# A two-layer hybrid model on one core: the experts' gather in two rounded products

## What was changed

The normed rows are split once into a high and a low fp32r part (`xn_r`, in the tiles that the router's input used), the high one by ScalarE once the router's product is done, the low one by VectorE just ahead of the experts. The 0/1 matrix is written as fp32r. Each of the gather's 16 float32 products becomes two fp32r products of 128 columns, high part and low part, into the same PSUM block. TensorE waits for the low part ahead of the first gather.

```diff
--- before.py
+++ after.py
@@ -216,6 +216,8 @@
         hid = [tile(1)[:, 0:W], tile(1)[:, W:]]
         hgT = (4, 5, 1)
         y_tok, select, selectT = tile(6), tile(7)[:, 0:NB * CAP], tile(7)[:, 256:256 + SEQ]
+        select_r = rtile(7)[:, 0:NB * CAP]
+        xn_r = (27, 8, 2)
         FFN_EARLY = 13
 
         def halves(where):
@@ -584,8 +586,10 @@
                 pe.wait_ge(sem("select_ready"), n + 1)
                 for kt in range(KT):
                     for b in range(NB):
-                        last = mm(pb(2, 2)[:, kt * CAP:(kt + 1) * CAP], xn[:, b, kt * P:(kt + 1) * P],
-                                  select[:, b * CAP:(b + 1) * CAP], b == 0, b == 1)
+                        q = slice(b * D + kt * P, b * D + (kt + 1) * P)
+                        for i, part in enumerate(halves(xn_r)):
+                            last = mm(pb(2, 2)[:, kt * CAP:(kt + 1) * CAP], part[:, q],
+                                      select_r[:, b * CAP:(b + 1) * CAP], b == 0 and i == 0, b == 1 and i == 1)
                 last.then_inc(sem("gathered"), 1)
 
             def scatter(n, m):
@@ -604,6 +608,8 @@
 
 
                 n0 = done // N_EXP * (N_EXP + 1)
+                if not done:
+                    pe.wait_ge(sem("xn_lo"), 1)
                 gather(n0)
                 with pe.Fori(0, N_EXP) as e:
                     def beside(g):
@@ -1183,6 +1189,8 @@
                             ffn(DENSE_GROUPS, 0, NB, [0, 0])
                         else:
                             small_out(DEPTH)
+                            act.wait_ge(sem("router_done"), 1)
+                            copy(halves(xn_r)[0], xn.rearrange("p b d -> p (b d)")).then_inc(sem("xn_hi"), 1)
                             act.wait_ge(sem("top_diff"), 1)
                             f(top[:, 11, 0:2], top[:, 10, 0:2], ACT.Exp).then_inc(sem("top_exp"), 1)
                             uses = [(DENSE_GROUPS + 1) // 2, DENSE_GROUPS // 2]
@@ -1343,7 +1351,7 @@
                 def choose(e):
 
                     for b in range(NB):
-                        last = v.tensor_scalar(select[:, b * CAP:(b + 1) * CAP], c("iota"), column(ranks, b, e), None,
+                        last = v.tensor_scalar(select_r[:, b * CAP:(b + 1) * CAP], c("iota"), column(ranks, b, e), None,
                                                ALU.is_equal)
                     last.then_inc(sem("select_ready"), 1)
 
@@ -1647,6 +1655,8 @@
                         v.tensor_scalar(overflow[:, :], top[:, 16, 0:1], float(CAP), None, ALU.is_gt) \
                             .then_inc(sem("overflow_known"), 1)
                         dve.wait_ge(sem("overflow_known"), 1)
+                        dve.wait_ge(sem("xn_hi"), 1)
+                        low(xn_r, slice(0, NB * D), xn.rearrange("p b d -> p (b d)")).then_inc(sem("xn_lo"), 1)
                         experts(DENSE_GROUPS, 0, 0)
                         with dve.If(dve.value_load(overflow[0:1, 0:1], min_val=0, max_val=1) > 0):
                             experts(DENSE_GROUPS + EXP_GROUPS * N_EXP, N_EXP, 1)
```

## The computation

```python
def moe_swiglu(h, w_router, w_gate, w_up, w_down):
    t = h.reshape(b * s, d)                       # 256 x 1024, the normed rows
    logits = (t @ w_router).astype(jnp.float32)
    top_val, top_idx = lax.top_k(logits, TOP_K)   # 2 of 8
    top_w = jax.nn.softmax(top_val, axis=-1)
    combine = jnp.sum(one_hot(top_idx, 8) * top_w[..., None], axis=1)
    y = jnp.zeros_like(t)
    for e in range(N_EXPERTS):                    # gate and up 1024 x 3584, down 3584 x 1024
        y = y + combine[:, e:e + 1] * swiglu(t, w_gate[e], w_up[e], w_down[e])
    return y.reshape(b, s, d)
```

## The kernel as it stood

| | before |
|---|---|
| median of 3 runs | 2326.66 us (2326.4 to 2328.73) |
| span of the profiled execution | 2325.2 us |
| its TensorE busy | 2032.1 us, 87% |
| its VectorE busy | 1541.7 us, 66% |
| its ScalarE busy | 1215.9 us, 52% |
| HBM read | 502.04 MB, 216 GB/s over the span |

### One profiled run, no edit

How to read it: one execution, slowest core, us unless ns; L and a number is a source line. 1 busy time by engine, 2 the same in 40 slices (tenths; PEclk the granted TensorE clock), 3 DMA queues, 4 the chain that set the end, 5 groups by cost and what they waited for, 6 DMA issues and landing times.

```text
span 2325.2 us, 28516 instructions
## 1 busy us (share of the span) xinstructions
PE 2032.1 (87%) x10946; PEld 1740.4 (75%) x10946; DVE 1541.7 (66%) x1333; ACT 1215.9 (52%) x1167; POOL 18.8 (1%) x19
## 2 busy tenths in 40 slices
PE   4979886969997989885976999999999999999997
PEld 4778885867886878785965777878787777878785
DVE  3856445534443856445635978888797978878786
ACT  3344243434332444242434777677676767767674
POOL 0000000000000000000000000000000000000000
PEclk9999997988998999998987999999999999999999
DMA  5434132536633433232534999999899999999894
GB/s 187 146 98 145 58 106 82 181 109 193 195 127 109 144 110 123 77 109 73 186 112 136 352 320 343 340 320 364 297 367 317 343 320 341 342 320 365 295 367 151
DMA packets 354316, 504.11 MB, mean 217 GB/s; under 512 B 16741, under 2 KB 269257, under 8 KB 354121
## 3 DMA queue, kind: packets, MB, share of 16 engines
q1 hardware_dynamic: 348176, 493.93, 63.4%
q10 hardware_dynamic: 6072, 9.22, 1.2%
HBM read 502.04 MB, written 1.05 MB: 216 GB/s over the span
## 4 chain that ended last, share of the span: by engine, by line
issue 49%; PE 37%; DVE 8%; ACT 5%; ACTq 1%; POOL 1%; DVEq 0%; POOLq 0%
PE psum L418 10%; PE psum L420 9%; PE psum L419 9%; PE psum L411 6%; DVE work L1213 3%; PE psum L414 2%; ACT work L872 2%; ACT work L875 1%; ACT work_r L875 1%; DVE work_r L1213 1%; DVE work L1228 1%; POOL pow_out L857 1%; ACTq L893 0%; DVE work L1269 0%; DVE work L1557 0%
## 5 line engine op out<-in xcount | busy, mean ns | idle before, releaser
L1213 DVE TENSOR_TENSOR work_r<-work,work_r 128x2048 fp32r<-128x2048 f32 (+1 forms) x569 | 1081.0, 1915 | 346.4 <-ACT work_r L875 337.0
L418 PE MATMUL psum<-work_r,work_r 128*128 128x512 f32 (+1 forms) x2920 | 1060.5, 363 | 81.5 <-DVE work_r L1213 53.0
L875 ACT ACTIVATE work_r<-work 128x2048 fp32r<-128x2048 f32 (+1 forms) x573 | 911.6, 1607 | 271.8 <-PE psum L420 233.0
L419 PE MATMUL psum<-work_r,work_r 128*128 128x512 f32 (+1 forms) x2920 | 1039.2, 356 | 0.0
L420 PE MATMUL psum<-work_r,work_r 128*128 128x512 f32 (+1 forms) x2920 | 1039.1, 356 | 0.0
L418 PEld LDWEIGHTS psum<-work_r,work_r 128*128 128x128 f32 x2920 | 561.4, 192 | 169.9 <-DVE work_r L1213 56.5
L420 PEld LDWEIGHTS psum<-work_r,work_r 128*128 128x128 f32 x2920 | 560.4, 192 | 76.8
L419 PEld LDWEIGHTS psum<-work_r,work_r 128*128 128x128 f32 x2920 | 562.0, 192 | 73.3 <-issue 1.9
L414 PE MATMUL psum<-const,work 128*128 128x128 f32 x666 | 122.1, 320 | 136.8 <-DVE work L1228 80.3
L411 PE MATMUL psum<-work 128*128 128x128 f32 (+4 forms) x1192 | 189.2, 321 | 46.7 <-ACT work L875 31.5
L414 PEld LDWEIGHTS psum<-const,work 128*128 128x128 f32 x666 | 99.8, 167 | 162.0 <-DVE work L1213 55.4
(11 more groups left out here) (121 smaller groups left out, 475.0 us busy)
## 6 DMA issues: line engine op xcount, KB each, us to landing
work<-in_w_gate_exp_dram SPq DMA_DIRECT2D x224, 512.0 KB, 4.9
work<-in_w_up_exp_dram SPq DMA_DIRECT2D x224, 512.0 KB, 6.0
work<-in_w_down_exp_dram SPq DMA_DIRECT2D x112, 1024.0 KB, 6.6
work<-in_w_in_dram SPq DMA_DIRECT2D x128, 512.0 KB, 4.6
work<-in_w_gate_dense_dram SPq DMA_DIRECT2D x22, 512.0 KB, 4.1
work<-in_w_up_dense_dram SPq DMA_DIRECT2D x22, 512.0 KB, 5.1
work<-in_w_down_dense_dram SPq DMA_DIRECT2D x11, 1024.0 KB, 5.0
work<-in_w_kv_x_dram SPq DMA_DIRECT2D x16, 512.0 KB, 4.9
```

Of the source, the lines that this page charges most:

```text
L418: nc.tensor.matmul(o, a[0], b[0], start=first, stop=False, skip_group_check=not check)
L419: nc.tensor.matmul(o, a[0], b[1], start=False, stop=False, skip_group_check=not check)
L875: return nc.scalar.activation(o, i, ACT.Copy)
L1213: return v.tensor_tensor(o, a, b, op)
```

## Expected

TensorE was taken to set the pace inside an expert, with slack at the gathers between experts. Only VectorE's subtraction at the entry added time, +2.3 us or 0.1%, giving 2329.0 us, range 2326.0 to 2345.5 us.

## Timing with the edit

About level: a run takes 0.15% more time than it did.

| | before | after |
|---|---|---|
| median of 18 runs each | 2327.21 us (2326.4 to 2329.2) | 2330.35 us (2329.45 to 2333.05) |
| ratio to before, 95% interval | | 1.0015 [1.0008, 1.0021] |
| profiled execution, its own time | | 2331.77 us |
| span / mean granted clock | 2325.2 us / 0.951 | 2330.0 us / 0.946 |

The kernel is 3.1 us slower by the medians, 0.13%, and 0.15% by the ratio. (Of the later kernels one had a slow run: with the float32 gather put back, one of 12 runs took 4107.56 us; its ratio leaves that run out, and its median without it is 2326.92 us.) The page of after: its busy times, the granted clock in 40 slices, and the groups of the gather's products (columns: busy us, mean ns of one, idle before).

A forecast was written before the change was run, and what follows sets the result against it.

The forecast's parts named there:

- The products' distance is set by the weight load: In the gather: the full weight load sets the distance, about 0.12 us, so 32 fp32r products stay near 3.7 us.
- ScalarE's copy is hidden: At the entry to the experts: ScalarE's copy takes 1.91 us where ScalarE idles 3.21 us, so it adds nothing.
- A gather between experts has about 0.9 us of slack behind it: Between experts: the last down product starts 0.93 us after the gather's end, held by VectorE; a shorter gather brings nothing.
- the last rival below: First gather: products at twice the rate give back about 3 us, time 2326 us; no chance of its own given.
- stands ahead of the first selection: At the entry: VectorE's subtraction takes 2.29 us; first gather and weight stream wait behind it; +2.3 us, 0.1%.
- The first gather runs at the low clock, 32 records in 6.27 us, and should stay so.: At the entry to the experts: the first gather keeps its 6.27 us at the low clock, so no change.
- The rival on the slow side: All gathers: fp32r products no faster per column than float32, 7.3 us a gather; +19 us, 2345.5 us; slower side 0.40.

## Review

### Why the forecast time held and its reason did not

The forecast was 2329.0 us, 2.3 us more than the 2326.66 us known then, all of it from VectorE's subtraction ahead of the first selection. Measured were 2330.35 us against 2327.21 us, 3.1 us more, within the range of 2326.0 to 2345.5 us. That the two sizes lie near each other is luck: the 2.3 us were put on VectorE's subtraction, which makes part of the measured 3.1 us at most, and the clock, put at no change, makes most of it.

**The main cause is TensorE's clock at the entry to the experts.** The two fp32r products of 128 columns keep TensorE's records as dense as the float32 product did, but with them the granted clock stays at 0.5 (1.2 GHz): through the whole first gather, which takes 7.06 us instead of 6.27 us, and until 16.4 us after the overflow flag, where before it first rose after 5.7 us, within the gather, and after one more fall was at full speed through the experts from 12.5 us on. With the float32 gather put back and the whole split left in, the kernel took 2327.04 us (ratio to the kernel before 0.9996 [0.9987, 1.0005]): the clock rose within the gather, which took 5.24 us. With the fp32r products made 256 columns wide, just as many of them, it took 2327.12 us (0.9998 [0.9989, 1.0007]), again with the clock at 1.0 before the gather's end. In both the clock rose about 3 us after the first gather's start. With 128 columns it did not rise in the 7.06 us of that gather, with the split in place and with the split moved, nor in 13.88 us with the gather issued twice; so the moment at which the gather starts does not explain it.

With 64 columns the kernel took 2335.76 us (1.0033 [1.0021, 1.0045]). There the entry is as with 128 columns (132.50 us from the flag to the second selection, against 132.51 us), and the 5.4 us more lie behind it: two of the seven distances between selections are 1.2 us longer, and the end of the kernel, from the ninth selection on, is 2.4 us longer. Between experts the clock fell to 0.5 behind none of the gathers before, with the float32 gather put back, or with 256 columns; behind two with 128 columns, where the distances did not grow (and behind none where each gather was issued twice); and behind seven with 64. The number of the products is the same in all three fp32r kernels, and their distance nearly (0.114 us, and 0.12 us with 256 columns); the columns differ, and the time falls as they grow.

Point by point:

- *The products' distance is set by the weight load, so a gather stays near 3.7 us.* Right between experts: 3.77 us against 3.74 us before, and 3.74 us with half the columns, the loads 0.114 us apart in both. The Trainium skill, page "TensorE: Matmul & The Clock Gate", section "LDWEIGHTS (loading the stationary operand)", has a load take the number of its columns divided by 1.2 in nanoseconds, an estimate of 107 ns for 128 columns. At the full clock the trace is near it, with 114 ns; at the half clock it shows 32 loads in 6.90 us, 216 ns each, and there the measurement decides.
- *ScalarE's copy is hidden.* Right: it ends at 1242.39, and what ScalarE waits for next comes 0.93 us later.
- *A gather between experts has about 0.9 us of slack behind it, and a shorter one gains nothing.* Right on the slack: with half the products the down product behind it waited 2.77 us for VectorE instead of 0.98 us. But a shorter one can lose, by the clock, as the last rival below shows. With each gather issued twice, the kernel took 2346.39 us; a boundary grew by 0.77 us where 1.0 us was expected, and the last gather cost 2.3 us.
- *VectorE's subtraction "stands ahead of the first selection" and costs 2.3 us.* It does stand there, and the first selection comes 2.2 us later. The weight stream, too, starts 6.1 us after the flag instead of 3.9 us. But neither is the price of the change: beside the float32 gather both delays were there and cost nothing that was measured (2327.04 us), and with it moved out of the way while the fp32r gather stayed, the kernel still took 2330.01 us (1.0010 [1.0001, 1.0018]). In the profile with the float32 gather the 2.2 us came back behind the selection: 5.24 us of gather for 6.27 us, and 1.5 us less from the first product to the second selection.
- *"The first gather runs at the low clock, 32 records in 6.27 us, and should stay so."* This is the step that failed. The 6.27 us were not a gather at the low clock but one within which the clock rose; at the low clock throughout, the gather of 32 fp32r records takes 7.06 us. The prediction put nothing on the clock: it took it as given to the gather, whatever the products were. What the runs showed is that it depends on them: with the split left in and only the gather's products changed, the clock rose or did not, and the kernel took 2327.04 or 2330.35 us.

The rival on the slow side, fp32r products that run no faster per column than float32 (+19 us; its terms give 2345.7 us, not 2345.5 us), did not occur; had the gather become that long, the run with each gather issued twice shows that the time forecast for it, 2345.5 us, would have been about right. The other one, a gather faster by half and 2326 us, is answered by the gather with half of its products: it did not come out at 2326 but at 2331.98 us (1.0019 [1.0010, 1.0028]), since the clock fell behind the shorter gathers: the entry was 3.5 us shorter, but two of the seven boundaries took 1.1 and 1.2 us longer and the end 2.4 us.

The Trainium skill, the same page, section "Part 1: The HAM clock gate (the "warmup" mystery)", says that the gate follows how busy TensorE has lately been. If "busy" is read off the profile's busy column, the trace does not bear this out: from 1250 to 1255 TensorE shows 5.00 us of 5.00 us busy with the fp32r products of 128 columns, and the clock is still at 0.50 when they end.

What stays open: each kernel has one profile, so how the clock at the entry differs between runs of one kernel was not seen. How much of the 3.1 us is the split's when the fp32r gather stands is not resolved, since its removal gave 0.3 us by the medians, 1.6 us by the profiles, and the two intervals overlap. Why the clock rose in the profile before, fell and rose again, while with the split kept it rose once, was not tried. And in the profile a float32 product of 128 columns is two records of 128 columns, at the same distance as two fp32r products (0.21 us at the half clock); what they do differently, that the clock rises with the one and not with the other, no run shows.

### What to carry to other kernels

Where a stage starts after TensorE has been idle, its first products can set not only their own time but the clock of what follows. Here two fp32r products of 128 columns in the place of a float32 one left the busy share as it was, and still the clock stayed at half speed; read the granted clock in windows, beside the busy column. And a shortening of TensorE's work at a place with slack is not free of effect: here half a gather made the kernel slower.

### What the runs showed of the hardware that I had not expected

- fp32r products with a full weight load start 0.114 us apart with 64 columns as with 128, and 0.12 us apart with 256, at the full clock; 0.21 us apart at the half clock with 128. Products narrower than 128 columns are no faster here.
- A float32 product of 128 columns is two records 0.114 us apart, so it takes as long as two fp32r products of the same width.
- Fp32r products of 128 columns without a gap, for 13.88 us, left the granted clock at 0.50; with 256 columns at the same distance it rose within 3 us.
- A kernel with twice the columns in its gather took 2327.12 us, one with the columns as they should be 2330.35 us, one with half of them 2335.76 us.
- In the run with 64 columns the granted clock was 0.50 from 1519.6 to 1526.0 us, behind the third gather, and the distance between the two selections around it was 132.8 us where 131.5 us is usual.
